# Own buffers for the last convolutions, stores waited for in the next stage, and two first taps on ScalarE

### Which function is being tuned?

```python
h = rms_norm(x, norm_g) * (1.0 + scale) + shift
u = h @ w_in                       # (2048 + 128 tokens, 1024) x (1024, IN_W)
(a_q, a_kv, a_r, a_g, b_xbc, b_dt, b_z, c_v, c_gl, c_g, d_q, d_k, d_v, d_g) = split_proj(u)
...
xbc = silu(dwconv(b_xbc, ssd_conv_w, ssd_conv_b))      # 512 channels, 3 taps
...
g = c_v * sigmoid(c_gl)                                # 256 channels
y = layer_norm(dwconv(g, cf_conv_w, cf_conv_b), ...)   # 31 taps
o_c = silu(y) * silu(c_g)          # each branch is multiplied by a silu gate of its own
...
x = x + gate * (concat(o_a, o_b, o_c, o_d) @ w_out)
```

### What does the change do?

Four things are done. The context group of the three-tap convolution gets buffers of its own (`XY_ctx`, `XH_ctx`, in raw weight buffers 0 and 1), and VectorE runs the last two convolutions one after the other, then their two silus, then the last product `glu(END)`. The last two stores to `scratch_GR` are no longer waited for at the end of the channels stage but at the start of the gates stage. The last gate tile gets a buffer of its own (raw weight buffer 3), and its store is waited for in the heads stage. The first tap of the long convolution's two windows moves from VectorE to ScalarE.

```diff
 channels_phase
-        XY, XH = (W.raw[i][:, :].rearrange("p (f t) -> p f t", f=4) for i in (2, 3))
+        XY, XH, XY_ctx, XH_ctx = (W.raw[i][:, :].rearrange("p (f t) -> p f t", f=4) for i in (2, 3, 0, 1))
+        Y_OF, H_OF = (XY, XY_ctx), (XH, XH_ctx)
...
             store_x(END - 1)
             store_x(END)
+            store_x(NGRP)
             sp.wait_ge(q["g_ready"], END + 2 + START)
             for at, a, e in ((END * GROUP, 0, GROUP), (YC_CTX, GROUP, GROUP + P)):
-                sp.dma_start(S.GR[...], TG[:, :, a:e]).then_inc(q["g_stored"], 16)
-            store_x(NGRP)
+                sp.dma_start(S.GR[...], TG[:, :, a:e]).then_inc(K.last_g_stored, 16)
...
-            sp.wait_ge(q["g_stored"], 16 * (NGRP + 1) + START)
+            sp.wait_ge(q["g_stored"], 16 * END + START)
             sp.wait_ge(q["xc_stored"], 16 * NGRP + START)
...
             def conv_x(g):      # VectorE
-                dve.wait_ge(q["xc_stored"], 16 * g + START)
+                if g < NGRP:
+                    dve.wait_ge(q["xc_stored"], 16 * g + START)
+                else:
+                    dve.wait_ge(q["next_lo"], DC + START)
...
             low(CTX)
-            for g in (END - 1, END):
-                conv_x(g)
-                conv_silu(g)
+            conv_x(END - 1)
+            conv_silu(END - 1)
+            conv_x(END)
+            conv_x(NGRP)
+            conv_silu(END)
+            conv_silu(NGRP)
             glu(END)
-            conv_x(NGRP)
-            conv_silu(NGRP)
 gates_phase
+        def gate_of(n):
+            return GT[n % 2] if n < NT - 1 else W.raw[3]
...
         def _(sp):
+            sp.wait_ge(K.last_g_stored, 32 * (l + 1) + START)
             for i in range(2):
                 sp.dma_start(win[i][:, :, :], S.GR[...]).then_inc(q[f"win_loaded{i}"], 16)
...
+            sp.wait_ge(K.last_x_stored, 16 * (l + 1) + START)
             load_next(0)
             load_next(1)
...
-                sp.dma_start(S.G[...], GT[n % 2][:, :]).then_inc(q[f"gt_stored{n % 2}"], 16)
+                sp.dma_start(S.G[...], gate_of(n)[:, :]).then_inc(q[f"gt_stored{n % 2}"] if n < NT - 1 else K.last_gate_stored, 16)
...
-            sp.wait_ge(q["gt_stored0"], 16 * (NT + 1) // 2 + START)
+            sp.wait_ge(q["gt_stored0"], 16 * NLAT // 2 + START)
...
         def _(act):
+            def first_tap(i):
+                act.wait_ge(q[f"win_loaded{i}"], 16 + START)
+                act.wait_ge(q["setup"], 1 + START)
+                act.wait_ge(q["conv_stored"], 16 * i + START)
+                for f in range(2):
+                    act.activation(GY[:, f, :], win[i][:, f, 0:WIN], ACT.Identity, scale=fw[:, f, 0:1], bias=fb[:, f:f + 1]).then_inc(q["first_tap"], 1)
+
+            act.wait_ge(K.last_g_stored, 32 * (l + 1) + START)
             for k in range(2 * NT):
+                if k in (0, NT + 1):
+                    first_tap(k // NT)
                 act.wait_ge(q["done"], k + 1 + START)
...
             def tap(i, k):      # VectorE
-                if k == 0:
-                    dve.wait_ge(q[f"win_loaded{i}"], 16 + START)
-                    dve.wait_ge(q["conv_stored"], 16 * i + START)
+                if k == 1:
+                    dve.wait_ge(q["first_tap"], 2 * i + 2 + START)
...
-                    if k == 0:
-                        conv(dve.tensor_scalar(y, win[i][:, f, 0:WIN], fw[:, f, 0:1], fb[:, f:f + 1], ALU.mult, ALU.add))
-                        continue
...
-            taps = [(i, k) for i in range(2) for k in range(KW)]
+            taps = [(i, k) for i in range(2) for k in range(1, KW)]
 heads_phase
                 if n == 4:
...
+                    sp.wait_ge(K.last_gate_stored, 16 * (l + 1) + START)
```

More of the change, by code:

```diff
@@ L504, in store_x @@
                 sp.dma_start(S.XC[:, :, g * GROUP:g * GROUP + width(g)].rearrange("f p t -> p f t"),
-                             XY[:, :, 0:width(g)]).then_inc(q["xc_stored"] if g < NGRP else K.last_x_stored, 16)
+                             (XY if g < NGRP else XY_ctx)[:, :, 0:width(g)]).then_inc(q["xc_stored"] if g < NGRP else K.last_x_stored, 16)
             def load_next(c):
@@ L530, in _ @@
             store_x(END)
+            store_x(NGRP)
             sp.wait_ge(q["g_ready"], END + 2 + START)
             for at, a, e in ((END * GROUP, 0, GROUP), (YC_CTX, GROUP, GROUP + P)):
-                sp.dma_start(S.GR[:, :, KW // 2 + at:KW // 2 + at + e - a].rearrange("f p t -> p f t"), TG[:, :, a:e]).then_inc(q["g_stored"], 16)
-            store_x(NGRP)
+                sp.dma_start(S.GR[:, :, KW // 2 + at:KW // 2 + at + e - a].rearrange("f p t -> p f t"), TG[:, :, a:e]).then_inc(K.last_g_stored, 16)
             if first:
@@ L726, in silu @@
                 act.wait_ge(q["xy_ready"], g + 1 + START)
-                act.wait_ge(q["xc_ready"], g + START)
-                act.activation(XH[:, :, 0:width(g)], XY[:, :, 0:width(g)], ACT.Tanh).then_inc(q["xh_ready"], 1)
+                if g < NGRP:
+                    act.wait_ge(q["xc_ready"], g + START)
+                    act.activation(XH[:, :, 0:GROUP], XY[:, :, 0:GROUP], ACT.Tanh).then_inc(q["xh_ready"], 1)
+                else:
+                    act.wait_ge(q["next_lo"], DC + START)
+                    act.activation(XH_ctx[:, :, 0:P + 2], XY_ctx[:, :, 0:P + 2], ACT.Tanh).then_inc(q["xh_ready"], 1)
             def high(c):
@@ L847, in conv_x @@
             def conv_x(g):
-                X, w_ = XB[g % 2], width(g)
+                X, w_, XY = XB[g % 2], width(g), Y_OF[g == NGRP]
                 dve.wait_ge(q["xb_ready"], 2 * g + 2 + 2 * max(0, g - END + 1) + START)
@@ L872, in conv_silu @@
             def conv_silu(g):
-                w_ = width(g)
+                w_, XY, XH = width(g), Y_OF[g == NGRP], H_OF[g == NGRP]
                 dve.wait_ge(q["xh_ready"], g + 1 + START)
@@ L982, in gates_phase @@
         names = ("win_loaded0 win_loaded1 next_loaded0 next_loaded1 next_hi next_lo done tanh_ready gt_ready "
-                 "gt_stored0 gt_stored1 setup conv_steps conv_ready conv_stored").split()
+                 "gt_stored0 gt_stored1 setup first_tap conv_steps conv_ready conv_stored").split()
         q = {n: s.sem(n) for n in names}
@@ L1010, in _ @@
                 m = tile_of[n]
-                sp.dma_start(S.G[m * P:(m + 1) * P, :], GT[n % 2][:, :]).then_inc(q[f"gt_stored{n % 2}"], 16)
+                sp.dma_start(S.G[m * P:(m + 1) * P, :], gate_of(n)[:, :]).then_inc(q[f"gt_stored{n % 2}"] if n < NT - 1 else K.last_gate_stored, 16)
                 if n == NLAT // 2 - 1:
@@ L1093, in _ @@
                     dve.wait_ge(q["tanh_ready"], k + 1 + START)
-                    if h == 0 and n >= 2:
+                    if h == 0 and 2 <= n < NT - 1:
                         dve.wait_ge(q[f"gt_stored{n % 2}"], 16 * (n // 2) + START)
-                    dve.scalar_tensor_tensor(GT[n % 2][:, h * HB:(h + 1) * HB], TH[k % 2][:, :], 1.0, b[k % 8][:, :],
+                    dve.scalar_tensor_tensor(gate_of(n)[:, h * HB:(h + 1) * HB], TH[k % 2][:, :], 1.0, b[k % 8][:, :],
                                              ALU.add, ALU.mult).then_inc(q["gt_ready"], 1)
@@ L2908, in __init__ @@
         self.small_early, self.s_early, self.si_zeroed = (self.early.sem(n) for n in ("small", "s", "si_zeroed"))
-        self.last_x_stored, self.last_conv_stored = (self.early.sem(n) for n in ("last_x", "last_conv"))
+        self.last_x_stored, self.last_conv_stored, self.last_g_stored, self.last_gate_stored = (
+            self.early.sem(n) for n in ("last_x", "last_conv", "last_g", "last_gate"))
         self.w_loaded = Scope(nc, x, "w_in")
```

### Where does the old version spend its time?

One profiled execution on the slowest core, in us unless ns is written; L12 is line 12 of the kernel. 1 busy time (PEld: TensorE's weight loads), 2 busy tenths in 40 slices (PEclk: granted clock), 3 DMA queues, 4 the chain that ended last, 5 costly groups with the idle time before them and its releaser, 6 DMA issues. The chain is left out here.

```text
span 3747.4 us, 49792 instructions
## 1 busy us (share of the span) xinstructions
PE 3491.5 (93%) x17409; PEld 2495.0 (67%) x17409; DVE 2660.9 (71%) x5078; ACT 1470.5 (39%) x3062; POOL 788.7 (21%) x519
## 2 busy tenths in 40 slices
PE   6999999688999999989969999996889999999899
PEld 4988788565566554548869887885656665544587
DVE  4549978786455489967735499787865554999676
ACT  4631134492344444441146311343924443444311
POOL 0000000003677810001100000000038787000010
PEclk8999999797999999989979999997979999999899
DMA  7535468616312222124455354686141221320243
GB/s 247 201 132 178 159 181 229 156 33 185 117 56 58 47 47 61 33 79 157 167 157 200 134 178 158 181 230 156 32 94 50 69 49 31 72 48 14 99 170 133
DMA packets 337539, 447.50 MB, mean 119 GB/s; under 512 B 129248, under 2 KB 267904, under 8 KB 320672
## 3 DMA queue, kind: packets, MB, share of 16 engines
q1 hardware_dynamic: 318048, 322.28, 27.9%
q0 software_dynamic: 17216, 122.17, 12.1%
q10 hardware_dynamic: 2048, 0.14, 0.0%
HBM read 290.46 MB, written 153.90 MB: 119 GB/s over the span
## 5 line engine op out<-in xcount | busy, mean ns | idle before, releaser
L2457 ACT ACTIVATE attn_Pb<-attn_ST 128x1024 f32<-128x1024 f32 x544 | 548.3, 1026 | 890.6 <-PE attn_ST L2279 500.0
L1994 POOL TENSOR_TENSOR attn_acc<-attn_acc,attn_Pb 128x1024 f32<-128x1024 f32 x240 | 577.8, 2407 | 145.7 <-ACT attn_Pb L2457 132.9
L2293 PE MATMUL attn_OT<-attn_Pb,attn_V 128*64 128x512 f32 x2176 | 513.8, 603 | 0.0
L2483 DVE TENSOR_REDUCE attn_mx<-attn_p 128x1 f32<-128x512 f32 x448 | 287.9, 684 | 310.1 <-PE attn_p L2215 309.3
L2492 DVE TENSOR_REDUCE attn_mx<-attn_p 128x1 f32<-128x1024 f32 x272 | 331.7, 1219 | 100.5 <-PE attn_p L2215 96.1
L1080 DVE SCALAR_TENSOR_TENSOR gate_GY<-gate_win,w_in_fw,gate_GY 128x1096 f32<-128x1096 f32 x240 | 310.7, 1352 | 0.4
L1994 DVE TENSOR_TENSOR attn_acc<-attn_acc,attn_Pb 128x1024 f32<-128x1024 f32 x240 | 291.5, 1215 | 27.3 <-ACT attn_Pb L2457 26.7
L2293 PEld LDWEIGHTS attn_OT<-attn_Pb,attn_V 128*64 128x64 f32 x2176 | 138.1, 136 | 249.4 <-issue 203.7
L619 PE MATMUL chan_b<-w_in_turned,w_in_hi 128*128 128x256 f32 x896 | 257.4, 287 | 17.6 <-DVE chan_hl L835 12.7
L620 PE MATMUL chan_b<-w_in_turned,w_in_lo 128*128 128x256 f32 x896 | 254.5, 284 | 0.0
L621 PE MATMUL chan_b<-chan_hl,w_in_hi 128*128 128x256 f32 x896 | 253.5, 283 | 0.0
(11 more groups left out here) (396 smaller groups left out, 7420.5 us busy)
## 6 DMA issues: line engine op xcount, KB each, us to landing
w_in_turned<-scratch_HT POOLq DMA_DIRECT2D x66, 1024.0 KB, 5.4
scratch_HT<-w_in_turned SPq DMA_DIRECT2D x34, 512.0 KB, 3.1
scratch_HT<-chan_hl SPq DMA_DIRECT2D x34, 512.0 KB, 4.8
scratch_G<-gate_GT SPq DMA_DIRECT2D x34, 512.0 KB, 2.9
out_G<-scratch_G SPq DMA_DIRECT2D x30, 512.0 KB, 4.7
scratch_QM<-head_QST SPq DMA_DIRECT2D x34, 384.0 KB, 3.7
scratch_KM<-head_KST SPq DMA_DIRECT2D x34, 384.0 KB, 4.8
w_in_raw<-in_w_in SPq DMA_DIRECT2D x96, 128.0 KB, 3.1
```

Source lines behind the costliest of these rows:

```text
L1994: ins = eng.tensor_tensor(sums[:, :], sums[:, :], prob[:, :], ALU.add)
L2293: mm = pe.matmul(OT[o * HD:(o + 1) * HD, :], V[par][:, kt, :], Pb[unit % NPB][:, o * 512:(o + 1) * 512], start=(kt == 0), stop=(kt == NKT ...
L2457: act.activation(Pb[unit % NPB][:, :], ST[unit % 2][:, :], ACT.Exp).then_inc(q["exp_done"], 1)
L2483: ins = dve.tensor_reduce(mx[B % 2][:, t, 2 * w + c:2 * w + c + 1], half, AX.X, ALU.max)
```

### How fast was the old version?

| | |
|---|---|
| median of 3 runs | 3753.69 us (3750.16 to 3756.73) |
| profiled execution, its own time | 3749.09 us |
| its span in the profile | 3747.4 us |
| mean granted TensorE clock | 0.955 of full |
| TensorE busy | 3491.5 us, 93% of the span |
| VectorE busy | 2660.9 us, 71% |
| ScalarE busy | 1470.5 us, 39% |
| GpSimd busy | 788.7 us, 21% |

### What happened to the run time?

Change in run time: +0.18%.

The changed kernel is slower: 3761.62 us in the median (3753.53 to 3767.57), where the kernel before, run beside it, took 3753.69 us (3749.96 to 3757.25). The ratio is 1.0018, with a 95% interval of 1.001 to 1.0026, so 4 to 10 us were lost.

What follows compares the result with a forecast made beforehand. The prediction took VectorE to set the end of the gates stage. Per layer it summed -0.6 + 0.8 - 1.4 = -1.2 us, -2.4 us in all, giving 3751 us, range 3744 to 3757.

Steps and rivals of the forecast that it cites:

- VectorE, not TensorE, ends the gates stage: Gates stage: VectorE sets the end, waiting 4.3 us for a store; an earlier TensorE gains nothing unless VectorE starts earlier.
- The step that had VectorE's second tap 0.6 us earlier: Channels to gates: TensorE starts about 2.4 us earlier, window loads 1.5 us; ScalarE's pair takes 2.3 us, VectorE's took 1.61.
- The loads of the convolution's windows were put 1.5 us earlier: Start of gates stage: window loads only about 1.5 us earlier, since they must now wait for the last gating stores.
- The step that had VectorE 0.8 us later at the second window: Middle of gates stage: VectorE waits 4.3 us for the store plus 2.3 on ScalarE, instead of 4.3 plus 1.6.
- these two cancel: Gates stage: VectorE's 0.6 us gain at the first window and 0.8 us loss at the second were taken to cancel.
- the sum: Both hand-overs and the middle of the gates stage: -0.6 + 0.8 - 1.4 = -1.2 us a layer, -2.4 us in all.
- SyncE no longer waits 1.4 us for the last gate store: Gates to heads: SyncE's wait for the last gate store goes away, 1.4 us less a layer.
- The way to end slower that the prediction named: Gates stage: taps queue behind tanhs and a weight split, window load behind a store, 2.5 us each; about 3761 us.

### Why was the prediction wrong?

The prediction was 3751 us, 2.4 us less than before, in a range of 3744 to 3757 us. Measured were 3761.62 us, above that range, a ratio of 1.0018 (1.001 to 1.0026): a small loss where a small gain was forecast.

The main cause is the two pairs of first taps on ScalarE. With those alone put back on VectorE, and all else of the change kept, the ratio to the kernel before was 0.9998 (0.9989 to 1.0007). With each of them made twice, the ratio rose to 1.0051 in the changed kernel and, with the taps as the only change, to 1.0032: what was added came through to the end. Every tap of a window adds to the same accumulator, so the second waits for the first wherever it is made; VectorE is relieved of 5.6 us of work and stands idle for longer. The views of the accumulator before and after (duration in ns: least, median, most; first and last start in us) show the price of one tap, before:

```profile
L1080 DVE SCALAR_TENSOR_TENSOR gate_GY<-gate_win,w_in_fw,gate_GY x240: 1341/1352/1360, 279.3 to 2338.1; 128x1096 f32<-128x1096 f32 x120
L1075 DVE TENSOR_SCALAR gate_GY<-gate_win,w_in_fw,w_in_fb x8: 843/848/854, 277.7 to 2248.7; 128x1096 f32<-128x1096 f32 x8
```

and after:

```profile
L1073 ACT ACTIVATE gate_GY<-gate_win,w_in_fb,w_in_fw x8: 1287/1296/1306, 277.3 to 2254.1; 128x1096 f32<-128x1096 f32 x8
```

The tap that was moved was the cheapest that VectorE had, 848 ns where the others take 1352, and ScalarE needs 1296 for it. The Trainium skill, "VectorE: DVE Perf Modes", section "The perf-mode tier table", puts `tensor_scalar` on fp32 in SBUF in the 2x mode and `tensor_tensor`, with two tensors as sources, in 1x. In the trace the operation with one tensor as source took 848 ns and that with two 1352, which agrees in direction. The Trainium skill, "ScalarE: Activation LUTs", section "What ACT_TABLE_LOAD costs", gives 186 ns plus 0.833 ns a column plus about 93 ns for each per-partition operand, 1285 ns by estimate for 1096 columns with two; the measured 1296 ns agrees. The Trainium skill, "ScalarE: Activation LUTs", section "Rules for kernel authors", advises VectorE for multiplying and adding, and 848 against 1296 ns for the same tap bears that out.

Point by point, for the first layer. Distances are counted from the last matmul of the channels stage, which starts at 261.26 us, before at 261.59:

- That VectorE, not TensorE, ends the gates stage was right. With only the channels stage changed (own buffers, new order, gating stores waited for in the gates stage), TensorE started the gates stage 3 us sooner after that matmul in each layer, and the ratio was 0.9997 (0.9988 to 1.0006).
- The step that had VectorE's second tap 0.6 us earlier failed: it came 0.9 us later (279.87 us for 279.26). The loads of the convolution's windows were put 1.5 us earlier, and were issued 0.3 us later (270.61 for 270.68), because SyncE waited 3.4 us in the gates stage for the gating stores. So the wait that was moved into this stage ate the gain of its earlier start. The first tap began only 0.1 us earlier, and from its start to the second tap were 2.6 us on ScalarE, before 1.5.
- The step that had VectorE 0.8 us later at the second window was right in kind and too small. VectorE stood 7.27 us for the store of the first window's result (both windows use one accumulator, so the second waits for it) and for the taps; before, it waited 4.29 us and made the pair in 1.61, together 5.9. That is 1.4 us. ScalarE's pair took 2.50 us, not 2.3, and the store was released 4.7 us after its issue, before 4.3.
- So the main step that failed is that these two cancel: the first has the other sign, and the two add. VectorE's last gate ended 2.0 us later (468.38 us for 466.71), where the sum had it 0.2 us later. In the second layer its last tap came 1.0 us later. (By the prediction's own figures its two terms are 0.8 us earlier and 0.7 us later, and its 7.05 us for the window loads run from their issue, not from TensorE's start, 7.02; neither slip changes the outcome.)
- That SyncE no longer waits 1.4 us for the last gate store was right and even too small: the heads' first matmul came 1.5 us after VectorE's last gate, before 3.7, so 2.1 us were won. What the sum put at nothing is that the next stage pays it back. With that store still in flight, VectorE was released by the norm gains that the heads' first tile needs at 481.06 us for 478.56, and TensorE stood 3.47 us for their product; before, it did not wait there. It then ran at half clock: its granted clock from 485 to 490 us was 0.50 of full, 1.2 GHz for 2.4, where the kernel before had 1.00. The clock is the last column but two of these rows (stretch, length, then busy time of each engine), after:

```profile
480.00:485.00 5.00, 1.53 (x7) 0.95 (x7) 3.49 (x16) 0.98 (x2) 0.53 (x1) 0.83 0.61 167
485.00:490.00 5.00, 5.00 (x19) 5.00 (x18) 0.04 (x1) 0.55 (x2) 0.00 (x0) 0.50 0.34 108
```

  and before:

```profile
485.00:490.00 5.00, 5.00 (x23) 3.75 (x22) 0.00 (x0) 2.34 (x11) 0.00 (x0) 1.00 0.60 206
```

  With the own buffer of the last gate tile and its later wait as the only change, the ratio was 1.0000 (0.9991 to 1.0009): won at the stage's end, lost in the next stage's first tile. In the five profiles with that store not waited for, the stretch from the heads' first matmul to the first transposed query heads took 35.8 to 36.8 us in the first layer, in the five others 31.4 to 34.4, of which the kernel before has the shortest. By the profiles of the kernel before and the changed one alone, the first tile would look like the main cause; the times show that it is not. With the store waited for again in the changed kernel, TensorE's wait fell to 1.1 us and the ratio stayed at 1.0018 (1.0009 to 1.0027).
- The way to end slower that the prediction named, taps behind other work on ScalarE and window loads behind stores, each for 2.5 us, gave 3761 us, and the time is the measured one. Half of its reason held: the window loads did stand behind stores. The other half did not: at the second window ScalarE had finished its tanh and its weight split and stood idle for 2.81 us, until the store landed. The 2.5 us were assumed, and VectorE's last gate came 2.0 us later and not 5, so that the number fits is luck.

What stays open is the size. By the traces the taps cost 1 to 3 us a layer, and as the only change they raised the ratio to 1.0005 (0.9996 to 1.0014); the three parts alone add up to 1.0002, the whole measured 1.0018. The intervals are wide enough to meet. A part can be a real interplay of two parts of the change: the earlier start of TensorE brings GpSimd's loads of later tiles forward, and the slower taps put the store of the first window's result back. With the taps doubled in the changed kernel such a load was issued 0.62 us ahead of that store, which was released 10.5 us after its issue; with the same taps in the kernel before, the load came 1.45 us behind and the store took 4.3 us. In the profile of the changed kernel itself the load came 0.73 us behind and the store took 4.7 us, so there this is worth 0.4 us. Whether it was more in other executions, whose times spread over 14 us where those of the kernel before spread over 7, is not shown.

### What carries over to other kernels?

Moving an operation to an idle engine helps only if the busy engine has something else to do meanwhile. Where its next operation needs the result, compare the durations of that operation on the two engines and add the hand-over; the cheapest operation of a chain is the last one to move. A wait that is moved from the end of one stage to the start of the next is only gone if what comes behind it there is not on the path: look up the first load of the next stage, and who waits for it.

### What did the runs show of the hardware?

Putting six small gain loads of 32 to 96 KB ahead of two weight loads of 256 and 288 KB did not bring them in sooner: 11.9 us from the first issue to the release of VectorE, and 11.3 us (469.73 to 481.06) from the first load of that stage to the same release with the weights ahead. After TensorE had stood 3.47 us in the heads' first tile, its granted clock was 0.50 of full from 485 to 490 us; with the last gate store waited for it stood 1.06 us there, and the clock from 485 to 495 us was 1.00. And the same store of 1096 KB was released 4.3 to 10.5 us after its issue: 4.3 with GpSimd's next load of 1024 KB 1.2 us or more behind it, 10.5 with such a load issued 0.62 us ahead of it.
